# The final norm moved into the last two experts, and the first projection written out turned

**Trace summary.** The page is one execution under the profiler, slowest core; times in us unless marked ns, Lnnn a source line. Parts: engine busy times, 40 slices in busy tenths (PEclk is TensorE's granted clock), DMA queues, the critical chain, the costliest instruction groups (busy, mean ns, idle before and its releaser), DMA issues. The chain is left out here.

```text
span 2550.3 us, 40834 instructions
## 1 busy us (share of the span) xinstructions
PE 2270.2 (89%) x15669; PEld 2084.0 (82%) x15669; DVE 1252.0 (49%) x1469; ACT 923.6 (36%) x1115; POOL 764.7 (30%) x881
## 2 busy tenths in 40 slices
PE   7997899999964699996099999999999999999980
PEld 5886587878753688885099999999999999999980
DVE  4332343425338356664645555555555555555543
ACT  3221445352623122221134444444444444444422
POOL 0000000000012667772354234444323344432003
PEclk9999899999975799998599999999999999999995
DMA  5554776777566345553346666676666666666637
GB/s 200 164 160 133 235 255 231 260 254 250 196 215 224 115 156 173 168 170 106 100 140 203 198 186 196 202 210 201 200 190 187 200 203 200 206 202 184 190 87 282
DMA packets 337379, 486.65 MB, mean 191 GB/s; under 512 B 24852, under 2 KB 261482, under 8 KB 335264
## 3 DMA queue, kind: packets, MB, share of 16 engines
q1 hardware_dynamic: 323104, 437.40, 52.4%
q0 software_dynamic: 10752, 35.79, 6.7%
q10 hardware_dynamic: 3456, 12.58, 1.3%
HBM read 385.44 MB, written 100.27 MB: 190 GB/s over the span
## 5 line engine op out<-in xcount | busy, mean ns | idle before, releaser
L1749 DVE TENSOR_TENSOR p_w_lo<-p_raw,p_w_hi 128x2048 fp32r<-128x2048 f32 x189 | 433.7, 2294 | 224.2 <-ACT p_w_hi L1707 224.2
L1707 ACT CAST p_w_hi<-p_raw 128x2048 fp32r<-128x2048 f32 x189 | 360.3, 1906 | 0.0
L71 PE MATMUL p_ps<-p_w_hi,p_t_hi 128*128 128x512 f32 x816 | 333.8, 409 | 29.1 <-DVE p_w_lo L669 18.9
L72 PE MATMUL p_ps<-p_w_lo,p_t_hi 128*128 128x512 f32 x816 | 325.2, 398 | 0.0
L73 PE MATMUL p_ps<-p_w_hi,p_t_lo 128*128 128x512 f32 x816 | 324.4, 398 | 0.0
L71 PE MATMUL p_G<-p_x_hi,p_w_hi 128*128 128x258 f32 x1024 | 292.0, 285 | 1.4 <-DVE p_x_lo L1753 1.4
L1929 POOL TENSOR_SCALAR p_hot<-lane,q_t 86x96 bf16<-86x96 f32 x366 | 292.5, 815 | 0.0
L71 PE MATMUL p_U<-p_x_hi,p_w_hi 128*128 128x258 f32 x1024 | 291.3, 284 | 0.0
L73 PE MATMUL p_G<-p_x_hi,p_w_lo 128*128 128x258 f32 x1024 | 289.8, 283 | 0.0
L72 PE MATMUL p_G<-p_x_lo,p_w_hi 128*128 128x258 f32 x1024 | 289.3, 283 | 0.0
L73 PE MATMUL p_U<-p_x_hi,p_w_lo 128*128 128x258 f32 x1024 | 288.8, 282 | 0.0
(11 more groups left out here) (285 smaller groups left out, 4658.7 us busy)
## 6 DMA issues: line engine op xcount, KB each, us to landing
p_raw<-in_w_gate SPq DMA_DIRECT2D x64, 1024.0 KB, 5.2
p_raw<-in_w_up SPq DMA_DIRECT2D x64, 1024.0 KB, 5.2
p_raw<-in_w_down SPq DMA_DIRECT2D x64, 1024.0 KB, 6.5
p_t_hi<-s_ht SPq DMA_DIRECT2D x68, 512.0 KB, 3.6
p_t_lo<-s_ht SPq DMA_DIRECT2D x68, 512.0 KB, 4.9
s_zq<-p_zs SPq DMA_DIRECT2D x68, 256.0 KB, 5.0
s_ht<-p_t_hi SPq DMA_DIRECT2D x17, 512.0 KB, 6.1
s_ht<-p_t_lo SPq DMA_DIRECT2D x17, 512.0 KB, 6.3
```

Of the source, the lines that this page charges most:

```text
L71: pe.matmul(out, a_hi, b_hi, start=start, stop=False)
L72: pe.matmul(out, a_hi, b_lo, start=False, stop=False)
L1707: act.copy(w_hi[i % 3][:], raw[:, i % 4]).then_inc(s["w_hi"], 1)
L1749: dve.tensor_tensor(w_lo[i % 3][:], raw[:, i % 4], f(w_hi[i % 3][:]), ALU.subtract).then_inc(s["w_lo"], 1)
```

**Old kernel.**

| what | us |
|---|---|
| median of 3 runs | 2551.04 |
| the profiled execution, its own time | 2552.13 |
| its span in the trace | 2550.3 |
| first matmul of the first projection starts | 21.89 |
| last copy of the first stage out of PSUM starts (0.69 long) | 243.43 |
| first load of the next stage is issued | 248.31 |
| last turn of the last expert's result ends | 2480.54 |
| first tile load of the final norm is issued | 2501.37 |
| last multiplication of the final norm starts (1.28 long) | 2545.89 |
| TensorE busy, of the whole span | 2270.2 (89%) |

**Reference program.**

```python
h = _rmsnorm(hs, norm1_g[l])                       # 16 meta tokens + 2048 rows, 1024 wide
z = jnp.einsum('btd,dc->btc', h, w_in)             # the change touches the first 1024 columns (lru_x, lru_gate)
...
gate, idx = lax.top_k(aff.transpose(0, 2, 1), cap) # each of 16 experts chooses cap = 258 rows
xs = jax.vmap(lambda hb, ib: hb[ib])(h, idx)
a = jnp.einsum('becd,edf->becf', xs, w_gate)
u = jnp.einsum('becd,edf->becf', xs, w_up)
y = jnp.einsum('becf,efd->becd', jax.nn.silu(a) * u, w_down)
...
hs = hs + _expert_choice_ffn(h, w_router[l], w_gate[l], w_up[l], w_down[l])
...
return _rmsnorm(hs[:, N_META:], final_g)
```

**Patch.** In the first stage the channels are now the output's partitions: a block of 128 weight columns is the stationary factor, and 272 to 512 normed rows move past it. The 17 tiles are gathered in five runs (3, 4, 4, 3, 3 tiles), the padding rows are left out, the results go to DRAM without being turned back, and the loops of this stage are written out. In the norm of that stage the mean is one GpSimd operation instead of two. The next stage reads its channels without the padding.

The block `final_norm` is gone. Tiles 0 to 9 of `acc` are loaded while expert 14 runs, ahead of its addition, and tiles 10 to 15 while expert 15 runs; they go through six buffers, with loads in GpSimd's queue and stores in ScalarE's. Rows that expert 14 or 15 changes are fetched again, normed and written over the output by indirect DMAs, expert 14's first, then expert 15's. Expert 15's result is not added to `acc` any more: it is added to the fetched rows in SBUF.

```diff
...
+    def run_of(t):
+        return next(r for r, (a, b) in enumerate(RUNS) if a <= t < b)
+    def place(t):
+        return (t - RUNS[run_of(t)][0]) * P
+    def width(r):
+        return (RUNS[r][1] - RUNS[r][0]) * P - (PAD if r == 0 else 0)
+    def turned_at(r, ct):
+        if r == 0:
+            return {0: [3], 1: [4], 6: [5], 7: [6]}.get(ct, [])
+        a, b = RUNS[r + 1] if r + 1 < len(RUNS) else (0, 0)
+        return [a + ct // 2] if ct % 2 == 0 and a + ct // 2 < b else []
     with ExitStack() as ctx:
...
+        def room(eng, t):
+            r = run_of(t)
+            if r >= 2:
+                wait(eng, mm, CT * (r - 1))
+                wait(eng, ht_st[r % 2], 32 * sum(run_of(u) % 2 == r % 2 for u in range(RUNS[r - 1][0])))
...
+                def store(t):
+                    b, cols = run_of(t) % 2, slice(place(t), place(t) + P)
+                    wait(sp, hi, 2 * t + 2)
+                    sp.dma_start(dr["ht"][t, 0].rearrange("p (k t) -> p k t", k=KC), f(t_hi[b][:, :, cols])).then_inc(ht_st[b], 16)
+                    wait(sp, lo, 2 * t + 2)
+                    sp.dma_start(dr["ht"][t, 1].rearrange("p (k t) -> p k t", k=KC), f(t_lo[b][:, :, cols])).then_inc(ht_st[b], 16)
+                def store_z(r, ct):
+                    e = CT * r + ct
+                    taken(sp, e)
+                    first = RUNS[r][0] * P + (PAD if r == 0 else 0)
+                    sp.dma_start(dr["zl"][ct, :, first:first + width(r)], zt[e % 4][:, 0:width(r)]).then_inc(z_st[e % 4], 16)
...
+                def take(r, ct):
+                    e = CT * r + ct
+                    if e % 2:
+                        return
+                    wait(act, mm, e + 1)
+                    wait(act, z_st[e % 4], 16 * (e // 4))
+                    act.copy(zt[e % 4][:, 0:width(r)], ps[2 + e % 6][:, 0:width(r)]).then_inc(ev_a, 1)
...
-                def project(it, c):
-                    n, b = 2 * it + c, c % 2
-                    wait(pe, hi, 2 * n + 2)
-                    wait(pe, lo, 2 * n + 2)
-                    for half in range(2):
-                        wait(pe, ev_v if half else ev_a, n)
-                        cols = slice(half * HALF, (half + 1) * HALF)
-                        for k in range(KC):
-                            last = three(pe, ps[2 + half][:], t_hi[b][:, k, :], t_lo[b][:, k, :],
-                                         w_hi[:, k, cols], w_lo[:, k, cols], k == 0, k == KC - 1)
-                        last.then_inc(mm, 1)
-
-                def turn_back(it, c):
-
-                    n, b = 2 * it + c, c % 2
-                    wait(pe, ev_a, n + 1)
-                    wait(pe, ev_v, n + 1)
-                    wait(pe, zt_a, n)
-                    wait(pe, zt_v, n)
-                    for k in range(KC):
-                        last = pe.transpose(ps[4 + k // 4][:, (k % 4) * P:(k % 4 + 1) * P], zs[b][:, k * P:(k + 1) * P], ident[:])
-                    last.then_inc(ztr, 1)
-
-                turn(0, 0)
-                turn(0, 1)
-
-                wait(pe, hi, 2)
-                wait(pe, lo, 2)
+                def project(r, ct, k):
+                    start = PAD if r == 0 else 0
+                    cols, e = slice(start, start + width(r)), CT * r + ct
+                    return three(pe, ps[2 + e % 6][:, 0:width(r)], w_hi[:, k, ct * P:(ct + 1) * P], w_lo[:, k, ct * P:(ct + 1) * P],
+                                 t_hi[r % 2][:, k, cols], t_lo[r % 2][:, k, cols], k == 0, k == KC - 1)
+                for t in range(3):
...
-                        project(it, c)
-
-                steps(0)
-                with pe.Fori(1, 7) as it:
-                    steps(it)
-                turn(7, 2)
-                for c in (1, 2):
-                    turn_back(7, c - 1)
-                    project(7, c)
-                turn_back(7, 2)
...
+                def slot(r, ct):
+                    e = CT * r + ct
+                    for t in turned_at(r, ct):
+                        if r or ct >= LEAD:
+                            turn(t)
+                    if e < LEAD:
+                        return
+                    if ct == 0:
+                        wait(pe, hi, 2 * RUNS[r][1])
+                        wait(pe, lo, 2 * RUNS[r][1])
+                    taken(pe, e - 6)
+                    for k in range(KC):
+                        last = project(r, ct, k)
+                    last.then_inc(mm, 1)
+                slots(pe, slot)
...
     NP = 3 * D // QC
     GU = 2 * D // QC
+    TILES = SEQ // P
+    FIRST = E - LATE
+    SQUARED = list(range(5, 15)) + list(range(17, 23))
...
+                def row_squares(n):
+                    wait(act, f_ld[n % XB], 16 * (n // XB) + 16)
+                    wait(act, s["fsq"], n)
+                    act.activation(junk[:], xf[n % XB][:], ACT.Square, accum_out=fsq[:, n:n + 1]).then_inc(s["fsq"], 1)
+                def row_store(n):
+                    wait(act, s["fy"], n + 1)
+                    act.dma_start(out[n * P:(n + 1) * P, :], xf[n % XB][:]).then_inc(f_st[n % XB], 16)
...
+                        if isinstance(e, int):
+                            for n in tiles_at(NP * (e - FIRST) + i):
+                                row_squares(n)
+                            for n in tiles_at(NP * (e - FIRST) + i - 1):
+                                row_store(n)
+                        if last and i == 7:
+                            patch_squares(0)
+                        if last and i > GU:
+                            last_squares(i - GU - 1)
...
+                def row_norm(n):
+                    wait(dve, s["frs"], n + 1)
+                    dve.scalar_tensor_tensor(xf[n % XB][:], xf[n % XB][:], frs[:, n:n + 1], fg[:], ALU.mult, ALU.mult).then_inc(s["fy"], 1)
+                def patch_norm(k):
+                    wait(dve, s["prs"], k + 1)
+                    for g, (_, n) in enumerate(groups):
+                        dve.scalar_tensor_tensor(prow[k][0:n, g, :], prow[k][0:n, g, :], prs[0:n, k, g:g + 1], fg[0:n, :],
+                                                 ALU.mult, ALU.mult).then_inc(s["py"], 1)
+                def weigh_last(q):
+                    wait(dve, s["ytr"], 4 * (E - 1) + q + 1)
+                    if q == 0:
+                        wait(dve, s["gate"], E)
+                        wait(dve, s["free"], E)
+                        wait(dve, s[f"pld{LATE - 1}"], 48)
+                    for g, (_, n) in enumerate(groups):
+                        part, add = (t[0:n, g, q * QC:(q + 1) * QC].rearrange("p (b c) -> p b c", b=2) for t in (ys, rows))
+                        last = dve.scalar_tensor_tensor(part, Y[0:n, :, g * P:(g + 1) * P], gates[0:n, E - 1, g:g + 1], add, ALU.mult, ALU.add)
+                    last.then_inc(s["ys"], 1)
+                    wait(dve, s["ys"], 4 * (E - 1) + q + 1)
+                    for g, (_, n) in enumerate(groups):
+                        part = slice(q * QC, (q + 1) * QC)
+                        last = dve.tensor_tensor(rows[0:n, g, part], ys[0:n, g, part], fg[0:n, part], ALU.mult)
+                    last.then_inc(s["ly"], 1)
+                def last_norm():
+                    wait(dve, s["psq"], NG * (LATE - 1) + NG * 4)
+                    dve.tensor_reduce(psq[:, LATE - 1, :], lsq[:], AX_X, ALU.add).then_inc(s["lsum"], 1)
+                    wait(dve, s["lsum"], 1)
+                    dve.tensor_scalar(pmean[:, LATE - 1, :], psq[:, LATE - 1, :], 1.0 / D, EPS, ALU.mult, ALU.add).then_inc(s["pmean"], 1)
+                    wait(dve, s["prs"], LATE)
+                    wait(dve, s["ly"], 4)
+                    for g, (_, n) in enumerate(groups):
+                        dve.tensor_scalar(rows[0:n, g, :], rows[0:n, g, :], prs[0:n, LATE - 1, g:g + 1], None, ALU.mult).then_inc(s["py"], 1)
...
+                def row_load(n):
+                    wait(pool, f_st[n % XB], 16 * (n // XB))
+                    pool.dma_start(xf[n % XB][:], dr["acc"][META + n * P:META + (n + 1) * P, :]).then_inc(f_ld[n % XB], 16)
...
+                def patch_rows(k):
+                    for g in range(NG):
+                        pool.indirect_dma_start(prow[k][:, g, :], None, dr["acc"], bass.IndirectOffsetOnAxis(ap=idx[:, FIRST + k, g:g + 1], axis=0)).then_inc(s[f"pld{k}"], 16)
+                def put_rows(k):
+                    for g, (_, n) in enumerate(groups):
+                        wait(pool, s["py"], NG * k + g + 1)
+                        pool.indirect_dma_start(out, bass.IndirectOffsetOnAxis(ap=oidx[0:n, k, g:g + 1], axis=0), prow[k][0:n, g, :], None,
+                                                bounds_check=SEQ - 1, oob_is_err=False).then_inc(s["pst"], 16)
...
                 one_hot(0)
                 gather(0)
                 one_hot(1)
                 for e in range(E):
+                    mine_ = READ[e - FIRST] if e >= FIRST else []
                     if e < E - 1:
                         gather(e + 1)
```

(153 more changed lines are left out.)

267 lines of the change are left out of this document (109 added, 158 removed).

**Effect.** The kernel now needs 1.6% less time.

| kernel | median, us | runs | ratio to the kernel before, 95% interval |
|---|---|---|---|
| before | 2552.28 | 4 (2546.78 to 2554.22) | 1 |
| changed | 2511.32 | 4 (2509.45 to 2511.81) | 0.9842 (0.9825 to 0.9859) |

The change takes 41 us off the kernel; 60 had been forecast. The two profiled executions (spans 2550.3 and 2509.4) tell where the lead of the new kernel is won and lost. A lead is the start of an event before minus its start after.

A forecast was written before the change was run, and what follows sets the result against it. TensorE was taken to bound the first stage and the last experts, then idle 70 us during the final norm. 2551 less 21 (first stage) less 43 (end) plus 4 (given back) made 2491 us, range 2472 to 2509.

The forecast's parts named there:

- What the moved norm gives back while it runs beside the experts: Last two experts: 17 MB more traffic brings the DMA share close to full, weights held up now and then; costs 4 us.
- The clock: Last two experts, worst case: transfers starve TensorE, granted clock falls to half, their 146 us double; about 2633 us.
- First stage: First stage: turns back leave TensorE's chain (16 us), narrower matmuls 8, last turn 2, later start 5 back; 21 us less.
- The forecast's line of cost against columns: First-stage matmuls: about 0.014 us plus 0.00043 per column each; new products 178 us against 187, 8 us less.
- The end: After the last turn: 70 us shrink to about 6 us of remaining work and two store rounds; saves about 43 us.
- Two rounds of three indirect stores: End of kernel: each round 10.7 us, from three issues of 1.5, two gaps of 0.3, a landing of 5.7.
- VectorE has room for 20 us more work over two experts: Last two experts: VectorE is 54% busy and gets 20 us over 146; that fits.

**Why the prediction was wrong.**

The prediction was 2491 us, range 2472 to 2509; measured were 2511.3. The kernel is 41 us faster because the first stage gives some 20 us and the end behind the last expert 42, while expert 15, with the norm's work threaded in, takes 20.8 us more. Direction and both gains were foreseen, and one term was mis-sized by a factor of five. The two traces differ by 40.9 us where 60 were forecast, and that term makes 17.6 of the 19.1 missing.

- **What the moved norm gives back while it runs beside the experts: 4 us forecast, 20.8 measured in expert 15 and 0.8 in expert 14.** This is the step that failed. It was sized as contention, by bandwidth: 17 MB more traffic in these two experts would bring the DMA share near 1, so weights would now and then be late. (The 140 GB/s put down for it is a slip: 17 MB over 146 us are about 115.) The share did come there (1.05 at 355 GB/s in expert 14), and that expert, with ten tiles, lost only 0.8 us. The main cause is the order of instructions on GpSimd and VectorE in expert 15. GpSimd's transfers that add expert 14's result to `acc` start 18.8 us after their data is ready, since they stand in its program behind the norm work (mean square to the power -0.5) of tile 9; the tiles read after them come late, and ScalarE waits 6.45 us for the first, with the silu behind it that frees the PSUM tile of TensorE's next product. Then six fetches of changed rows stand ahead of a power that VectorE waits for, with the activations behind it, and 3.7 us of norming those rows stand on VectorE ahead of the first multiplication of expert 15's result with its gates. With the additions placed earlier, the fetches later and the norms of the fetched rows spread, all transfers and arithmetic kept, the length of expert 15 fell from 88.5 to 73.8 us (67.7 before the change) and the kernel from 2511.3 to 2494.6. The DMA share was higher then than in the changed kernel (1.01 and 1.04 against 0.84 and 0.97 in the two stretches of 20 us from 2400). With seven eighths of the tiles' stores left out instead, 3.7 us of the 20.8 came back. The last 6.1 us of the 20.8 are not won back by any run: 2.7 are a stop in which ScalarE waits for fetched rows, the rest lower clock.
- **The clock.** TensorE's stops in expert 15 sum to 14.3 us, 12.9 more than before. The other 7.9 us are slow matmuls behind them (TensorE is busy for 74.2 us of the expert, 66.3 before): the granted clock is 1.00 through expert 14 and 0.91, 0.83 and 0.83 in the three 20 us stretches from 2420, so part of each runs at 1.2 GHz, the rest at 2.4. The Trainium skill, in TensorE: Matmul & The Clock Gate, HAM oscillation, tells of a kernel whose matmuls come in bursts with a DMA wait between them: each wait throttles the engine again, and the next burst starts slow. By that rule a stop costs more than its length, and the trace agrees, 7.9 us on top of 12.9. The prediction had the clock only in its worst case, half speed through both experts, and not as a surcharge on each stop.
- **First stage: 21 us forecast; the next stage's first load is issued 19.0 us earlier, and with this part alone the kernel was 17.5 us faster.** The mechanism is right: TensorE was the limit there, and the turns back and narrower products left its chain. The first product starts at 27.5 us, forecast 27, before 21.9. A matmul of 384 columns takes 0.176 us. The forecast's line of cost against columns, 0.014 us plus 0.00043 a column, gives 0.179 there, but misses its own two rows (0.125 and 0.234 us for 258 and 512 columns, where they have 0.119 and 0.229); its sum of 178 us for the products fits a constant of 0.008, with 0.014 it is 184. Of the 2 us too many, 0.6 is the first product (5.6 us later than before, not 5), and TensorE waits 1.60 and 0.61 us for VectorE before the turns at 55.86 and 60.57, in a stage where the kernel before has no such stop; no run follows them up. With this part alone the interval is wide, 10 to 20 us, so that run does not confirm the size by itself.
- **The end: 43 us forecast, 42.0 measured from the last weighing on.** Right in sum by luck, since two errors offset each other. Two rounds of three indirect stores, which write the changed rows over the output, were priced at 10.7 us each, after the additions of the kernel before. The first round took 7.2: its stores took 1.0 us each to issue, not 1.5, and landed 3.7 us behind the last issue, not 5.7. But a close of nearly 7 us was not counted: the last store is issued by 2499.2, the DMA engines move nothing from 2502.5 on, and the span ends at 2509.4.
- **VectorE has room for 20 us more work over two experts: right as a share, wrong as a question.** It was busy for 15.0 of 20 us at most in expert 14, and TensorE did not stop there. What cost in expert 15 was not how much work it got but which instruction stood in front of which.

**What to carry to other kernels.**

When side work is threaded into the programs of engines that feed a busy one, do not price it by busy shares or bandwidth alone. For each piece, ask what it waits for and what stands behind it in the same queue; here the additions, six fetches and the norms of the fetched rows stood in the wrong places, and moving them won back 14.7 of the 20.8 us that expert 15 had lost. Such stops hide behind each other: moving the additions or the fetches alone gave nothing that the kernel's time could show, moving both and spreading the norms gave 17 us, so read the next wait in the trace before calling a fix useless. And compare the stretch concerned, not only the kernel's time: the stages ahead of it varied by 9 us between the traces of kernels that share the new first stage.

**What the runs showed of the hardware.**

In the changed kernel ScalarE, VectorE and GpSimd each kept a ready instruction behind a waiting one. ScalarE's silu, whose product TensorE had finished by 2427.1, ran at 2435.11, behind the squares that waited 6.45 us for tile 10. VectorE's activation product, whose silu was done at 2435.69, ran at 2445.18, behind a norm that waited 4.18 us for its power. GpSimd's additions, ready at 2394.4, started at 2413.23, behind powers that waited up to 3.92 us for squares. The Trainium skill, in TensorE: Matmul & The Clock Gate, Architectural detail, calls the queues of ScalarE and VectorE strictly first in, first out, and GpSimd's so for each of its cores; the trace agrees.

DMA engines at a share of 1.01 to 1.05 and 299 to 362 GB/s did not starve TensorE: it was busy throughout one such stretch of 20 us in expert 14 of the changed kernel and two in the kernel with all three moves. At a share of 0.96 to 1.05 three additions took 12.3 us from the start of the last one's issue to landing, against 7.1 in the idle tail of the kernel before.

A GpSimd operation on one column took 0.19 us when VectorE was idle (at 2443.11) and 1.17 when it started at 2410.32 during a VectorE subtraction of two tiles in SBUF that ended at 2411.44:

```profile
2409.15 2.29 DVE L1809 TENSOR_TENSOR p_w_lo<-p_raw,p_w_hi 128x2048 fp32r<-128x2048 f32 x1 [2.91 <-ACT p_w_hi L1730]
...
2410.32 1.17 POOL L2062 TENSOR_SCALAR p_fmean<-p_fsq 128x1 f32<-128x1 f32 x1 [3.67 <-ACT p_junk L1741]
```

It ends within 0.1 us of VectorE's. The Trainium skill, in SBUF — State Buffer, SBUF: two separate sides, says that a VectorE operation with two inputs in SBUF and a GpSimd operation that reads SBUF exclude each other for the whole instruction; the trace agrees, with about 1 us here.
